# A pooling stage with four places for modulation weights, its mixes spread between quads, and the next FFN's norm and first weights moved into it

### What does this kernel compute?

```python
def modulation(c, w, b):
    m = jax.nn.silu(c) @ w + b
    shift, scale, gate = jnp.split(m, 3, axis=-1)
    return shift[:, None, :], scale[:, None, :], gate[:, None, :]

def swiglu(h, w_in, w_out):
    g, u = jnp.split(h @ w_in, 2, axis=-1)
    return (jax.nn.silu(g) * u) @ w_out

# each sub-layer, c being one vector per sequence:
sh, sc, gt = modulation(c, ada_w[i, s], ada_b[i, s])
h = rmsnorm(x, norm_g[i, s]) * (1 + sc) + sh
x = x + gt * f(h)
# layer 0: f = pool_mix, then f = swiglu
# layer 1: f = sparse attention, then f = swiglu; a last rmsnorm ends it

# pool_mix: four groups of 256 channels with windows 2, 4, 8, 16 over time
diff = (mean of the last w rows of h) - h
y = jnp.einsum('btgc,gcd->btgd', diff, w_grp).reshape(B, T, D) * scale
```

### What was edited?

The ring of quads has four places. TensorE does seven quads, then mix 0, quads 7 and 8, mix 1, quads 9 and 10, the sample mix, mix 2, quad 11, mix 3, quads 12 to 16, the sums of the first FFN's norm, and quad 17. ScalarE squares each finished tile of `xT`, VectorE adds up the eight squares into one tile `f_rstd`, and three matmuls with ones then give the sums; roots and reciprocals follow inside the opening. SyncE issues the FFN's first two weight loads into `f_raw` after the last quad's load. `f_raw` and `f_rstd` are allocated around both stages. The FFN of layer 0 skips its squares, sums, roots and reciprocals; the one of layer 1 keeps them. The small table `esel` is staged in `pool_s` once the differences are done. Cut to its core:

```diff
--- before.py
+++ after.py
 
...
+        self.rstd = sb("rstd", [P, T]) if rstd is None else rstd
         self.hs = sb("hs", [P, KD, NS])
...
@@ -380,7 +380,7 @@
 def front_phase(nc, c, d):
 
     E0 = 16
-    RING = 3
+    RING = 4
     with ExitStack() as ctx:
         sb = lambda n, s, dt=F32: ctx.enter_context(nc.sbuf_tensor(n, s, dt))
         sem = lambda n: c.new_sem(n)
@@ -388,10 +388,10 @@
         ada = sb("ada_raw", [P, RING, 2 * UNIT])
         craw = sb("ada_c", [P, KD, NSQ])
         mrow = sb("ada_mrow", [P, 2, P])
-        esel32 = sb("esel32", [P, 4, P])
         raw = sb("pool_raw", [P, UNIT])
         e = sb("pool_e", [P, 2, E0 + SEQ])
         s = sb("pool_s", [P, 2, E0 + SEQ])
+        esel32 = s[:, 0, 0:4 * P].rearrange("p (g n) -> p g n", g=4)
         es = sb("pool_es", [P, KD, NB, PST + NT])
         ss = sb("pool_ss", [P, 2, 2, NB, PST + NT])
         fs = sb("pool_fs", [P, KD, NB, NT])
...
@@ -407,16 +407,17 @@
...
-        silu_clear = sem("silu_clear")
+        silu_clear, esel_ready = sem("silu_clear"), sem("esel_ready")
+        xsq_ready, xsq_added, xs_sq, xs_summed = sem("xsq_ready"), sem("xsq_added"), sem("xs_sq"), sem("xs_summed")
+        s_added, s_read = sem("pool_s_added"), sem("pool_s_read")
+        xsum_ready, xvar_ready, xstd_ready, xrstd_ready = sem("xsum_ready"), sem("xvar_ready"), sem("xstd_ready"), sem("xrstd_ready")
-                  (c.wsel[:], d.wsel), (c.tri[:], d.tri), (esel32[:], d.esel), (c.quarter[:], d.quarter)]
+                  (c.wsel[:], d.wsel), (c.tri[:], d.tri), (c.quarter[:], d.quarter)]
-
@@ -435,6 +436,8 @@
                 if n >= RING:
                     sp.wait_ge(used, n + 1 - RING)
                 sp.dma_start(ada[:, n % RING, :], d.ada[n]).then_inc(ada_ready[n % RING], 16)
+            for a in range(2):
+                sp.dma_start(c.f_raw[:, a, :], d.ffn[0][a]).then_inc(c.f_raw_ready[a], 16)
 
         @block.scalar
         def _(act):
@@ -450,15 +453,45 @@
             for ch in range(NCH):
                 act.wait_ge(norm.var_ready, ch + 1)
                 act.activation(norm.rstd[:, cols(ch)], norm.rstd[:, cols(ch)], ACT.Sqrt).then_inc(norm.std_ready, 1)
-            for n in range(QN):
-                mod.copy_sums(act, n)
+            def copies(first, last):
+                for n in range(first, last):
+                    mod.copy_sums(act, n)
+
+            def scale(j):
+                act.wait_ge(diff_ready, j + 1)
+                act.activation(df[:, j, 0:SEQ], df[:, j, 0:SEQ], ACT.Copy, scale=c.mod[:, 0, KD + j, 0:1]).then_inc(scaled, 1)
+
+            def new_square(j):
+                act.wait_ge(added, 3 * (j + 1))
+                if j >= 2:
+                    act.wait_ge(xsq_added, max(j - 2, 1))
+                act.activation(norm.two[:, j % 2, 0:SEQ], c.xT[:, j, 0:SEQ], ACT.Square).then_inc(xsq_ready, 1)
+
+            copies(0, 7)
             act.wait_ge(mod_ready, 1)
-            for g in range(4):
-                for j in (2 * g, 2 * g + 1):
-                    act.wait_ge(diff_ready, j + 1)
-                    act.activation(df[:, j, 0:SEQ], df[:, j, 0:SEQ], ACT.Copy, scale=c.mod[:, 0, KD + j, 0:1]).then_inc(scaled, 1)
-                for n in between[g]:
-                    mod.copy_sums(act, n)
+            for j in range(5):
+                scale(j)
+            copies(7, 9)
+            scale(5)
+            new_square(0)
+            new_square(1)
+            copies(9, 11)
+            scale(6)
+            new_square(2)
+            new_square(3)
+            scale(7)
+            copies(11, 12)
+            new_square(4)
+            new_square(5)
+            act.wait_ge(s_added, 1)
+            act.activation(fs[:].rearrange("p k b t -> p k (b t)"), c.xT[:, :, SEQ:T], ACT.Square).then_inc(xs_sq, 1)
+            new_square(6)
+            new_square(7)
+            copies(12, 17)
+            for ch in range(NCH):
+                act.wait_ge(xvar_ready, ch + 1)
+                act.activation(c.f_rstd[:, cols(ch)], c.f_rstd[:, cols(ch)], ACT.Sqrt).then_inc(xstd_ready, 1)
+            copies(17, NQ)
 
         @block.gpsimd
         def _(pool):
@@ -502,6 +535,8 @@
             pool.sem_inc(s_diff, 1)
             pool.wait_ge(tail_ready, 1)
             pool.dma_start(d.o_pool_p.rearrange("k p n -> p k n"), tail[:]).then_inc(tail_out, 16)
+            pool.wait_ge(diff_ready, KD)
+            pool.dma_start(esel32, d.esel).then_inc(esel_ready, 16)
             pool.wait_ge(tail_out, 32)
 
         @block.tensor
@@ -514,10 +549,11 @@
             pe.wait_ge(ones_ready, 32)
             norm.pe_sums(pe)
             pe.wait_ge(c_ready, 1)
-            quads(range(QN))
+            quads(range(QN + 1))
             w = raw[:, :].rearrange("p (g k m) -> p g k m", g=4, k=2)
             pe.wait_ge(raw_ready, 16)
-            for g in range(4):
+
+            def mix(g):
                 pe.wait_ge(scaled, 2 * g + 2)
                 for m in range(2):
                     for ch in range(NCH):
@@ -527,15 +563,33 @@
                         for k in range(2):
                             last = pe.matmul(c.ps[:, q, 0:width(ch)], w[:, g, k, m * P:(m + 1) * P], df[:, 2 * g + k, prompt(ch)], start=(k == 0), stop=(k == 1))
                         last.then_inc(mixed, 1)
-                if g == 3:
-                    pe.wait_ge(s_diff, 1)
-                    pe.wait_ge(added, 19)
-                    for j in range(KD):
-                        h, m = divmod(j, 2)
-                        for k in range(2):
-                            last = pe.matmul(c.ps[:, 0, NS * j:NS * (j + 1)], w[:, h, k, m * P:(m + 1) * P], fs[:, 2 * h + k].rearrange("p b t -> p (b t)"), start=(k == 0), stop=(k == 1))
-                    last.then_inc(s_mixed, 1)
-                quads(between[g])
+
+            def mix_samples():
+                pe.wait_ge(s_diff, 1)
+                pe.wait_ge(row_ready, 11)
+                for j in range(KD):
+                    h, m = divmod(j, 2)
+                    for k in range(2):
+                        last = pe.matmul(c.ps[:, 6, P + NS * j:P + NS * (j + 1)], w[:, h, k, m * P:(m + 1) * P], fs[:, 2 * h + k].rearrange("p b t -> p (b t)"),
+                                         start=(k == 0), stop=(k == 1))
+                last.then_inc(s_mixed, 1)
+
+            mix(0)
+            quads(range(7, 9))
+            mix(1)
+            quads(range(9, 11))
+            mix_samples()
+            mix(2)
+            pe.wait_ge(s_read, 1)
+            quads(range(11, 12))
+            mix(3)
+            quads(range(12, 17))
+            pe.wait_ge(added, 24)
+            pe.wait_ge(xsq_added, KD - 1)
+            pe.wait_ge(xs_summed, 1)
+            for ch in range(NCH):
+                pe.matmul(c.ps[:, ch, 0:CH], c.ones[:, :], c.f_rstd[:, cols(ch)], start=True, stop=True).then_inc(xsum_ready, 1)
+            quads(range(17, NQ))
 
         @block.vector
         def _(dve):
...
@@ -566,8 +620,9 @@
                 gate = c.mod[:, 0, 2 * KD:3 * KD, 1:1 + NB].unsqueeze(3).to_broadcast([P, KD, NB, NT])
                 xs = c.xT[:, :, SEQ:T].rearrange("p k (b t) -> p k b t", t=NT)
                 dve.wait_ge(s_mixed, 1)
-                link(dve.tensor_tensor(tmp[:], c.ps[:, 0, 0:KD * NS].rearrange("p (k b t) -> p k b t", k=KD, t=NT), gate, ALU.mult))
-                link(dve.tensor_tensor(xs, xs, tmp[:], ALU.add))
+                dve.tensor_tensor(tmp[:], c.ps[:, 6, P:P + KD * NS].rearrange("p (k b t) -> p k b t", k=KD, t=NT), gate, ALU.mult).then_inc(s_read, 1)
+                dve.wait_ge(s_read, 1)
+                dve.tensor_tensor(xs, xs, tmp[:], ALU.add).then_inc(s_added, 1)
 
             def difference(j):
 
@@ -599,27 +654,56 @@
             dve.memset(e[:, 0, 0:E0], 0.0)
             link(dve.memset(e[:, 1, 0:E0], 0.0))
             dve.wait_ge(invc_ready, 16)
-            for j in range(4):
+            def add_squares(j):
+                dve.wait_ge(xsq_ready, j + 1)
+                if j > 1:
+                    dve.wait_ge(xsq_added, j - 1)
+                first = norm.two[:, 0, 0:SEQ] if j == 1 else c.f_rstd[:, 0:SEQ]
+                dve.tensor_tensor(c.f_rstd[:, 0:SEQ], first, norm.two[:, j % 2, 0:SEQ], ALU.add).then_inc(xsq_added, 1)
+
+            for j in range(5):
                 difference(j)
             dve.wait_ge(vec_ready, 16)
             modulation(0)
             dve.sem_inc(mod_ready, 1)
-            difference(4)
             difference(5)
             residuals(0)
             difference(6)
+            add_squares(1)
             residuals(1)
             difference(7)
+            add_squares(2)
+            add_squares(3)
+            sample_residuals()
             residuals(2)
             m = c.mod[:, 0]
             link(dve.tensor_tensor(tail[:], tail[:], m[:, KD:2 * KD, 0:1].to_broadcast([P, KD, PST]), ALU.mult))
```

(100 more changed lines are left out.)

### What does the profiler show before the change?

The page is one execution under the profiler, slowest core; times in us unless marked ns, Lnnn a source line. Parts: engine busy times, 40 slices in busy tenths (PEclk is TensorE's granted clock), DMA queues, the critical chain, the costliest instruction groups (busy, mean ns, idle before and its releaser), DMA issues. The chain is left out here.

```text
span 2569.6 us, 39663 instructions
## 1 busy us (share of the span) xinstructions
PE 2393.0 (93%) x14980; PEld 2061.4 (80%) x14980; DVE 1151.9 (45%) x2605; ACT 670.6 (26%) x1193; POOL 573.5 (22%) x404
## 2 busy tenths in 40 slices
PE   4889999999999998989969996698999999999997
PEld 3679999999999965366624443497999999999995
DVE  6664333333333352668835662415533333333336
ACT  2151111111111042567346671204211111111102
POOL 2203122211222005100045652210222112221111
PEclk8999999999999999989989998899999999999998
DMA  9712111011111034063130048501210111111101
GB/s 403 285 68 82 50 49 46 22 46 49 49 49 49 0 126 121 9 222 108 37 92 13 20 129 271 210 1 50 83 41 25 49 49 49 49 49 49 49 0 68
DMA packets 69172, 206.60 MB, mean 80 GB/s; under 512 B 9588, under 2 KB 31636, under 8 KB 56532
## 3 DMA queue, kind: packets, MB, share of 16 engines
q1 hardware_dynamic: 58992, 185.20, 20.1%
q0 software_dynamic: 6080, 15.19, 1.8%
q10 hardware_dynamic: 4004, 4.96, 0.6%
HBM read 188.52 MB, written 16.13 MB: 80 GB/s over the span
## 5 line engine op out<-in xcount | busy, mean ns | idle before, releaser
L748 PE MATMUL ps<-f_hhi,f_whi 128*128 128x352 f32 x2112 | 682.6, 323 | 3.6 <-DVE f_hlo L295 3.6
L749 PE MATMUL ps<-f_hhi,f_wlo 128*128 128x352 f32 x2112 | 676.8, 320 | 0.0
L750 PE MATMUL ps<-f_hlo,f_whi 128*128 128x352 f32 x2112 | 676.5, 320 | 0.0
L718 POOL TENSOR_TENSOR f_wlo<-f_raw,f_whi 128x2048 fp32r<-128x2048 f32 x62 | 285.2, 4602 | 1224.4 <-ACT f_whi L677 1040.8
L80 DVE SCALAR_TENSOR_TENSOR xT<-ps,mod,xT 128x352 f32<-128x352 f32 (+1 forms) x552 | 314.1, 572 | 206.5 <-PE ps L770 121.4
L748 PEld LDWEIGHTS ps<-f_hhi,f_whi 128*128 128x128 f32 x2112 | 396.0, 188 | 7.6 <-DVE f_hlo L295 6.5
L749 PEld LDWEIGHTS ps<-f_hhi,f_wlo 128*128 128x128 f32 x2112 | 397.0, 188 | 0.0
L750 PEld LDWEIGHTS ps<-f_hlo,f_whi 128*128 128x128 f32 x2112 | 395.7, 187 | 0.0
L768 PE MATMUL ps<-f_ahi,f_whi 128*128 128x352 f32 x1056 | 340.6, 323 | 0.0
L769 PE MATMUL ps<-f_ahi,f_wlo 128*128 128x352 f32 x1056 | 338.3, 320 | 0.0
L770 PE MATMUL ps<-f_alo,f_whi 128*128 128x352 f32 x1056 | 338.0, 320 | 0.0
(11 more groups left out here) (317 smaller groups left out, 2839.8 us busy)
## 6 DMA issues: line engine op xcount, KB each, us to landing
f_raw<-in_ffn SPq DMA_DIRECT2D x66, 1024.0 KB, 4.8
ada_raw<-in_ada SPq DMA_DIRECT2D x18, 2048.0 KB, 12.3
arena<-in_ckv SPq DMA_DIRECT2D x56, 256.0 KB, 3.2
xT<-in_ada SPq DMA_DIRECT2D x12, 1024.0 KB, 5.7
ai_w<-in_win SPq DMA_DIRECT2D x6, 1024.0 KB, 7.3
xT<-in_ckv SPq DMA_DIRECT2D x24, 256.0 KB, 2.7
xT<-in_xT SPq DMA_DIRECT2D x8, 528.0 KB, 7.7
x<-xT SPq DMA_DIRECT2D x8, 528.0 KB, 13.8
```

The source lines that it names most:

```text
L718: pool.tensor_tensor(wlo[:, a, :], raw[:, a % 2, :], whi[:, a, :].bitcast(F32), ALU.subtract).then_inc(w_lo, 1)
L748: pe.matmul(c.ps[:, bank, 0:CH], hi[:, k, side, :], hhi[:, k, col], start=(k == 0), stop=False)
L749: pe.matmul(c.ps[:, bank, 0:CH], lo[:, k, side, :], hhi[:, k, col], start=False, stop=False)
L750: last = pe.matmul(c.ps[:, bank, 0:CH], hi[:, k, side, :], hlo[:, k, col], start=False, stop=(k == KD - 1))
```

### How long did it take before?

| | |
|---|---|
| time, median of 3 | 2565.94 us (2565.53 to 2567.43) |
| the profiled execution | 2571.24 us, span 2569.6 us |
| PE busy | 2393.0 us, 93% |
| DVE busy | 1151.9 us, 45% |
| ACT busy | 670.6 us, 26% |
| DMA queue q1 | 185.20 MB, 20.1% of 16 engines' span |

### What happened to the run time?

Run time went down by 0.81%.

The changed kernel took 2548.51 us (median of 4 runs, 2543.74 to 2550.29) against 2566.68 us before; the ratio is 0.9919, with a 95% interval from 0.9905 to 0.9934, that is 17 to 24 us less. The profiled execution took 2543.74 us. Single executions of one kernel differ by 6 us and more here, and the two profiled ones differ by 27.5 us in span; so the reading goes by the opening, where the traces can be laid side by side, and by the medians of the runs.

The account below looks back on a forecast made before the run. It took the opening to be held by the modulation-weight stream and engines' fixed orders, then the FFN's unready norm and weights. First product 18 to 19 us earlier, less 1 us for the clock: 2565.9 - 17.9 = 2548 us, range 2541 to 2555.

Parts of the forecast that it names:

- The last quads wait for data because a place comes free late; with four it comes free near 113 us: Opening's weight ring: last two quads make TensorE wait 2.38 and 2.11 us; four places free the last's place near 113 us.
- the last quad's arrival at about 123 us: End of the opening's weight stream: from near 113 us, two loads of 4.9 us in line, landing about 123 us.
- The norm leaves the path: sums to about 125, reciprocals to about 132, the opening ends near 133: First FFN's norm moved into the opening: TensorE sums to about 125 us, three reciprocals to near 132, end near 133.
- the sum of terms: Opening's end to first FFN product: near 133 us, plus splits of 1.89 and 2.29 us and about 1.1 us.
- First product at 139 to 140, 18 to 19 us earlier: Start of the first FFN: its first product near 139 to 140 us against 158.22, 18 to 19 us earlier.
- The terms for the two splits and the first tile: Start of the first FFN: ScalarE split 1.89 us, VectorE split 2.29 us, first tile about 1.1 us.
- 1 us off for a lower clock at the start of the FFN: First FFN's start: 1 us taken off the gain, as TensorE has less work just before and may begin at a lower clock.
- Nearly all of it reaches the end: From the first product on: both kernels run the same TensorE-bound products, so nearly all the gain stays: 2565.9 - 17.9 = 2548.
- Slower if the mixes and last quads stick behind the added squares and adds: Opening's fixed orders: mixes and last quads stuck, opening ending 25 us later than thought, about 2573 us; chance of slower 0.02.

### Why was the prediction right?

The main cause of the 18 us less is that the first FFN's first product starts 20.6 us earlier, at 137.62 in place of 158.22 us, and that the first FFN, which TensorE bounds, takes the same time from there on. At its end the lead was still 21.1 us; its last `f_alo` tile in the kernel before, and then in the changed one (count, ns of one, first to last start):

```profile
L787 DVE TENSOR_TENSOR f_alo<-f0n_g,f_ahi x66: 524/526/528, 177.7 to 895.6; 128x352 fp32r<-128x352 f32 x66
```

```profile
L877 DVE TENSOR_TENSOR f_alo<-f0n_g,f_ahi x66: 524/525/528, 157.1 to 874.5; 128x352 fp32r<-128x352 f32 x66
```

The runs, by one profiled execution of each kernel, divide the 20.6 us into three steps. With a fourth place for the modulation weights as the only change, the first product came at 152.15 us: 6.1 us. With the opening changed as a whole but the norm back in the FFN it came at 148.50: another 3.65 us, from the new order in the opening (mixes spread between the quads, the fifth difference ahead of the modulation), which no run takes apart; the early weights lie idle behind the norm there. With the norm and the first weights in the opening it came at 137.62: another 10.9 us, in which the norm's place and its shorter form, 6 matmul instructions for the sums in place of 48, are not told apart. Of these, 4.4 us need the early weights, since the changed kernel with its first two weight loads at the FFN's start came to 142.01.

Point by point (a quad is one 2 MB load of modulation weights, a place its room in the ring):

- *The last quads wait for data because a place comes free late; with four it comes free near 113 us.* Right: the last quad's load was issued at 113.04 us, and at 122.49 in the kernel before. Three places in the changed kernel cost 7.2 us (first product at 144.84), and a fourth place in the kernel before won 6.1 us and ended the waits of 2.38 and 2.11 us for the last two quads. The prediction put the last quad's arrival at about 123 us; with the norm back in the FFN, where TensorE waits for it, it was multiplied from 123.28 us.
- *The norm leaves the path: sums to about 125, reciprocals to about 132, the opening ends near 133.* Right within 1 us: the sums ended at 124.0, the reciprocals at 131.2, and the FFN's first split began at 132.25 us. Only the squares and their adding left the path; sums, roots and reciprocals still stand on it, as the sum of terms had them. The norm put back in the FFN cost 10.9 us at the first product, and that kernel took 2557.34 us against 2570.74 of the kernel before in the same series, 13.4 us less.
- *First product at 139 to 140, 18 to 19 us earlier.* Near it: 137.62, which is 1.4 us before that range and 20.6 us earlier than in the kernel before. The terms for the two splits and the first tile were right (1.91 and 2.29 us, then 1.14 us); the FFN began 0.75 us before the 133 us of the sum, and 133 + 1.89 + 2.29 + 1.1 is 138.3, so that about 1 us of the 139 to 140 stands in no term, and the trace shows no such wait.
- *1 us off for a lower clock at the start of the FFN.* The clock did fall: 0.50 was granted from 130 to 140 us, after 9.70 us without a matmul, and the first products took 0.49 to 0.66 us each, against about 0.32 later. It cost nearly nothing there, since VectorE hands over one tile each 1.1 us and three such products, which overlap, fit into that: from the first product to the start of the nineteenth it took 6.20 us, against 6.08 us at the full clock in the kernel before. The Trainium skill, "TensorE: Matmul & The Clock Gate", section "What's actually happening", has two levels, 1.2 GHz when idle and 2.4 GHz when warm; the trace agrees, with 0.50 after the idle 9.70 us and 1.00 in the nine microseconds up to 122.
- *Nearly all of it reaches the end.* Right as far as it can be measured: 2566.68 - 2548.51 = 18.2 us in the medians, and the ratio's interval allows 17 to 24 us. That the median meets the forecast of 2548 within a microsecond is in part luck: the forecast gain of 17.9 us is 2.7 us short of the 20.6 measured at the first product, and the runs of the changed kernel alone are spread over 6.6 us. A part that was given back stands in the trace at the second FFN's norm. From the timeline of the kernel before, and then of the changed one:

```profile
1756.53 6.18 PE L255 MATMUL ps<-f1n_sq,ones 128*128 128x352 f32 x20 [3.11 <-ACT f1n_sq L247]
```

```profile
1727.38 7.76 PE L255 MATMUL ps<-f1n_sq,ones 128*128 128x352 f32 x20 [3.12 <-ACT f1n_sq L247]
```

  The same 20 matmuls took 1.6 us longer after the change: the granted clock was 0.84 in the ten microseconds from there, and 1.00 in the kernel before. In the traces of the two other kernels with the norm in the opening it was 0.71 and 0.84 at this place, and 1.00 in the two without. Why is not settled: the pause ahead of it is the same (3.11 and 3.12 us), and six traces can't tell a cause in the change from one in where the start happens to fall. Most of the rest of what differs between the six traces arises between the two FFNs, in code that all six share: from the first FFN's last `f_alo` tile to the second's first it took 891.3 us in the changed kernel, 897.8 before, and 897.2 to 902.5 in the other four. So of the 27.5 us between the two profiled spans 21.1 us stand at the first FFN's end and nearly all the rest arose there. The runs of one kernel were spread over 6 to 11 us.
- *Slower if the mixes and last quads stick behind the added squares and adds.* It did not happen: VectorE had added up the squares and gone on by 112.8 us, and waited 10.11 us for TensorE.

What bounds the opening now is the part of the forecast that went by the norm and not the part that went by the last quad: the norm's sums stand behind quad 16 in TensorE's program, and from their start to the first product it takes 15.6 us whether they start at 122.0 or, with three places, at 129.2 us. The last quad, whose arrival at 123 us the prediction worked out first, runs beside that chain; the one that counts is the quad ahead of the sums. The squares were added up by 112.50 us, 9.5 us before the sums began. Sums set further ahead among the quads would start the FFN earlier, by some 3 us as an estimate, since the last quad's turn ended at 127.70 us where no sums stood ahead of it; no run tests this.

### What carries over to other kernels?

Where a stage opens with work that needs only results of the stage before (a norm, a first weight load), look for idle time of its engines in that stage; here the squares of a norm and their adding went beside a weight stream that had to be waited for anyway, which with the early weights was worth 10.9 us, at the price of 7 us of work on VectorE, which had room. Move the whole chain together: with the norm moved but not the weight loads, 4.4 of the 10.9 us were lost again. And when a ring feeds an engine that also does other work in a fixed order, judge the number of places and the order of that work by the time at which the last transfer's place comes free, counting the transfers that stand in line ahead of it.

### What did the runs show of the hardware?

A 1 MB load with nothing ahead of it in its queue took 4.7 us from its issue to the ScalarE instruction that waited for it (issued at 131.93 us, used from 136.64, with the first weights loaded at the FFN's start). At the 429 GB/s of a saturated stretch the bytes need 2.4 us, so by estimate some 2.3 us are a fixed part; no run varied the size. The Trainium skill, "DMA: Bandwidth & Descriptors", section "Anatomy of one DMA — SWDGE (gpsimd) path", gives a fixed part of about 2.0 us for another way of issuing, from GpSimd; the estimate for this load, issued by SyncE, lies 0.3 us above it.

A granted clock of 0.50 is not always a loss: the first 18 products of the FFN, most of them at 0.49 to 0.66 us each, took 6.20 us to the start of the next, and 6.08 us at the full clock and 0.32 to 0.43 us each, because VectorE's tile each 1.1 us set the pace.
